# Interleaving an attention chunk's epilogue and compressed branch with main loops

## What was changed

Four pieces of work are moved, and their code is adapted.

- The tasks of a chunk are reordered: the window tasks of all heads first, then the selected tasks of all heads.
- The compressed branch (16 units) and the top-k (8 units, each one step for all 8 pairs of token tile and group) are issued between window tasks. It has its own `PTc` tiles (2) and PSUM bank `pC`, and all four token tiles of a head are evacuated in one round; `vc_aug` is cut from 129 to 128 columns so that four fit in a bank. The mask rows are copied from PSUM by VectorE instead of ScalarE.
- The epilogue's transposes, projection, row norm, residual and store become 22 units, issued between the selected tasks of the next chunk; those of the last chunk run after its loop. The normalisation of `att` into `attb` stays at the chunk's end.
- The two halves of the projection are summed in one bank (`attb` is scaled by the ratio of the two norms, from the new `ssq`), and VectorE evacuates it and `attT`. The residual is added in place in `ysb`, and `rnT` has 3 buffers.

```diff
+            PTc = Rot(k, p4, nc, "PTc", 2, [128, 512], BF16, with_dsem=False)
-            rnT = Rot(k, p4, nc, "rnT", 2, [128, 4, 512], BF16)
+            rnT = Rot(k, p4, nc, "rnT", 3, [128, 4, 512], BF16)
-            pW = [pst(f"pW{i}", [128, 512], F32, p4) for i in range(2)]
+            pW = [pst(f"pW{i}", [128, 512], F32, p4) for i in range(1)]
+            pC = pst("pC", [128, 512], F32, p4)
...
+            def make_cback(jc, rt, rtb):
+                units = []
+                def u_tr(half):
...
+                        k.op(DVE, lambda tl=tl, tl2=tl2: nc.vector.tensor_copy(out=attT[:, :, tl * 128:(tl + 1) * 128],
...
+                units.append(lambda: u_tr(0))
+                units.append(lambda: u_tr(1))
+                def u_mm(tl, half, part):
...
+                    if part == 0:
+                        for f in range(4):
+                            k.op(PE, lambda f=f: nc.tensor.matmul(pw[:, :], lhsT=rt[:, f, tl * 128:(tl + 1) * 128], rhs=wout[:, f, half * 512:(half + 1) * 512],
+                                                                  start=(f == 0), stop=False), reads=[rtb, wout_b], writes=[pwb])
+                    else:
+                        for f in range(4):
+                            k.op(PE, lambda f=f: nc.tensor.matmul(pw[:, :], lhsT=attT[:, f, tl * 128:(tl + 1) * 128], rhs=wout[:, 4 + f, half * 512:(half + 1) * 512],
+                                                                  start=False, stop=(f == 3)), reads=[attT_b, wout_b], writes=[pwb])
+                        k.op(DVE, lambda: nc.vector.tensor_scalar(out=yt[:, half * 512:(half + 1) * 512], in0=pw[:, :], scalar1=ssr[:, tt:tt + 1], scalar2=None, op0=ALU.mult),
+                             reads=[pwb, ssr_b], writes=[ytb])
+                def u_epi(tl):
...
+                    k.op(ACT, lambda: nc.scalar.activation(out=junk4[:], in_=yt[:], func=AF.Square, accum_out=s4[:, 0:1]), reads=[ytb], writes=[junk4_b, s4b])
+                    k.op(ACT, lambda: nc.scalar.activation(out=s4[:, 1:2], in_=s4[:, 0:1], func=AF.Sqrt, scale=1.0 / D, bias=EPS), reads=[s4b], writes=[s4b])
...
+                for tl in range(4):
+                    for half in range(2):
+                        for part in range(2):
+                            units.append(lambda tl=tl, half=half, part=part: u_mm(tl, half, part))
+                    units.append(lambda tl=tl: u_epi(tl))
...
                 for h in range(8):
-                    cur = cmp_S(h)
-                    if prev is not None:
-                        cmp_PV(h - 1, prev)
-                    prev = cur
-                cmp_PV(7, prev)
...
+                    pre.append(lambda h=h: u_cS(h))
+                    pre.append(lambda h=h: u_cPV(h))
+                for sidx in range(8):
+                    pre.append(lambda sidx=sidx: tk_stage(sidx))
-                for h in range(8):
-                    for br in (1, 2):
+                for br in (2, 1):
+                    for h in range(8):
...
+                pre_every = max(1, n_win // (len(pre) + 1))
+                cb_every = max(1, (n_sel - 2) // (len(cback) + 1)) if cback else 1
                 for i in range(len(tasks) + LOOK):
                     if i < len(tasks):
+                        if i == n_win:
+                            while pre:
+                                pre.pop(0)()
                         emit_S(tasks[i])
+                        if i < n_win:
+                            if pre and (i % pre_every == pre_every - 1):
+                                pre.pop(0)()
+                        else:
+                            if cback and ((i - n_win) % cb_every == cb_every - 1):
+                                cback.pop(0)()
                     if i - LOOK >= 0:
                         emit_PV(tasks[i - LOOK])
+                while cback:
+                    cback.pop(0)()
...
+                cback = make_cback(j, rt, rtb)
```

More of the change, by code:

```diff
@@ L220, in build @@
     addm_d = din("k_addm", [128, NT, 64])
-    ovl_d = din("k_ovl", [128, 2, 64], BF16)
+    ovl_d = din("k_ovl", [128, 2, 63], BF16)
     out_d = nc.dram_tensor("out", [S, D], F32, kind="ExternalOutput").ap()
@@ L272, in build @@
         ssr = sb("ssr", [128, NT], F32, mid)
+        ssq = sb("ssq", [128, NT], F32, mid)
         ssr_b = Buf("ssr")
@@ L513, in build @@
                  reads=[pstat_b], writes=[ssr_b])
-            k.op(ACT, lambda: nc.scalar.activation(out=ssr[:], in_=ssr[:], func=AF.Sqrt, scale=1.0 / 512, bias=EPS), reads=[ssr_b], writes=[ssr_b])
-            k.op(DVE, lambda: nc.vector.reciprocal(out=ssr[:], in_=ssr[:]), reads=[ssr_b], writes=[ssr_b])
+            k.op(ACT, lambda: nc.scalar.activation(out=ssq[:], in_=ssr[:], func=AF.Sqrt, scale=1.0 / 512, bias=EPS), reads=[ssr_b], writes=[ssr_b])
+            k.op(DVE, lambda: nc.vector.reciprocal(out=ssr[:], in_=ssq[:]), reads=[ssr_b], writes=[ssr_b])
         if upto <= 2:
@@ L523, in build @@
             cllo = sb("cllo", [128, 2, 8], F32, p4)
-            vc_aug = [sb(f"vca{g}", [128, 2, 129], BF16, p4) for g in range(2)]
+            vc_aug = [sb(f"vca{g}", [128, 2, 128], BF16, p4) for g in range(2)]
             cmp_b = Buf("cmp")
@@ L529, in build @@
                 k.dma(SP, cds, kcT[g][64:128, :], ce01_d, writes=[cmp_b])
-                k.dma(SP, cds, vc_aug[g][:, :, 65:129], ovl_d, writes=[cmp_b])
+                k.dma(SP, cds, vc_aug[g][:, :, 65:128], ovl_d, writes=[cmp_b])
                 k.op(DVE, lambda g=g: nc.vector.memset(vc_aug[g][:, :, 64:65], 1.0), writes=[cmp_b])
@@ L639, in build @@
             attT_b = Buf("attT")
-            rnT = Rot(k, p4, nc, "rnT", 2, [128, 4, 512], BF16)
+            rnT = Rot(k, p4, nc, "rnT", 3, [128, 4, 512], BF16)
             imp = sb("imp", [128, 4, 2, 64], F32, p4)
             imp_b = [Buf(f"imp{i}") for i in range(4)]
+            for i_ in range(4):
+                k.op(DVE, lambda i_=i_: nc.vector.memset(imp[:, i_, :, :], 0.0), writes=[imp_b[i_]])
             selbT = [sb(f"selbT{g}", [128, 512], BF16, p4) for g in range(2)]
@@ L647, in build @@
             smi = [0]
-            tk_a = sb("tk_a", [128, 64], F32, p4); tk_b_ = sb("tk_b", [128, 64], F32, p4)
-            tk8 = sb("tk8", [128, 16], F32, p4); tksel = sb("tksel", [128, 64], BF16, p4)
-            tk_buf = Buf("tk")
+            tk_a = sb("tk_a", [128, 8, 64], F32, p4); tk_b_ = sb("tk_b", [128, 8, 64], F32, p4)
+            tk8 = sb("tk8", [128, 8, 16], F32, p4); tksel = sb("tksel", [128, 8, 64], BF16, p4)
+            tk_bufs = [Buf(f"tk{u}") for u in range(8)]
             ssa = sb("ssa", [128, 8], F32, p4)
             ssa_b = Buf("ssa")
-            ysb = Rot(k, p4, nc, "ysb", 2, [128, D], F32, with_dsem=False)
+            ysb = Rot(k, p4, nc, "ysb", 2, [128, D], F32)
             xres = Rot(k, p4, nc, "xres", 2, [128, D], F32)
-            x1t = Rot(k, p4, nc, "x1t", 2, [128, D], F32)
             junk4 = sb("junk4", [128, D], BF16, p4)
@@ L665, in build @@
             pTT_b = Buf("pTT")
-            pW = [pst(f"pW{i}", [128, 512], F32, p4) for i in range(2)]
-            pW_b = [Buf(f"pW{i}") for i in range(2)]
+            pW = [pst(f"pW{i}", [128, 512], F32, p4) for i in range(1)]
+            pW_b = [Buf(f"pW{i}") for i in range(1)]
+            pC = pst("pC", [128, 512], F32, p4)
+            pC_b = Buf("pC")
             cnt = {"s": 0, "a": 0}
@@ L680, in small @@
                 return sm[:, 16 * i:16 * i + 16], sm_b[i]
+            att_written = set()
             def evac_group(pa, pab, stride, n, h, tl0, tt0, gate_idx, first, with_imp=False, g=None, first_in_group=False):
@@ L692, in evac_group @@
                     src = pa[:, i * stride:i * stride + 64]
+                    first = (h, tl) not in att_written
+                    att_written.add((h, tl))
                     if first:
@@ L699, in evac_group @@
                     if with_imp:
-                        idst = imp[:, tl, g, :]
-                        isrc = pa[:, i * stride + 65:i * stride + 129]
+                        idst = imp[:, tl, g, 1:64]
+                        isrc = pa[:, i * stride + 65:i * stride + 128]
                         if first_in_group:
@@ L731, in build, with nextW @@
             nxt_qs = load_qs(0)
+            wcnt = [0]
+            def nextW():
+                return pW[0], pW_b[0]
+            def make_cback(jc, rt, rtb):
+                units = []
+                def u_tr(half):
+                    for tl2 in range(2):
+                        tl = half * 2 + tl2
+                        for f in range(4):
+                            k.op(PE, lambda tl=tl, tl2=tl2, f=f: nc.tensor.transpose(out=pTT[:, (tl2 * 4 + f) * 128:(tl2 * 4 + f + 1) * 128], in_=attb[:, tl, f * 128:(f + 1) * 128], identity=ident[:]),
+                                 reads=[attb_b, ident_b], writes=[pTT_b])
+                    for tl2 in range(2):
+                        tl = half * 2 + tl2
```

(156 more changed lines are left out.)

## What the kernel has to compute

```python
sc = einsum('bgrqd,bgcd->bgrqc', qb, kc) - slopes * d_c        # compressed keys
p_c = softmax(where(d_c >= 0, sc, NEG));  o_c = p_c @ vc
imp = einsum('bgrqc,cj->bgqj', p_c, overlap)                   # importance of 64-token blocks
imp = where(forced, FORCED, where(visible, imp, NEG))
_, sel = top_k(imp, 16)
o_s = softmax(qb . k_s[sel] - slopes * d_s) @ v_s[sel]         # selected blocks
o_w = softmax(qb . k_w[window of 512] - slopes * d_w) @ v_w    # sliding window
att = gate0 * o_c + gate1 * o_s + gate2 * o_w
y = concat(rms_norm(rnn), rms_norm(att)) @ w_out
x = x + (1 + g1) * rms_norm(y)
```

## Where the time went without the edit

| what | value |
|---|---|
| median time | 4141.49 us (4140.04 to 4142.94) |
| profiled execution, its own time | 4143.06 us |
| its span (slowest core; the cores lie at 4127.0 to 4142.0) | 4142.0 us |
| busy PE / DVE / ACT over the span | 62% / 36% / 42% |
| first and last of the 8 normalisation steps at a chunk's end | 1324.1 and 2916.0 us |
| share of the chain that ended last, by engine | PE 41%, DVE 19%, ACT 14% |

### Its profile

How to read it: one execution, slowest core, us unless ns; L and a number is a source line. 1 busy time by engine, 2 the same in 40 slices (tenths; PEclk the granted TensorE clock), 3 DMA queues, 4 the chain that set the end, 5 groups by cost and what they waited for, 6 DMA issues and landing times.

```text
span 4142.0 us, 58329 instructions; the slowest of 8 cores (4127.0 to 4142.0 us)
## 1 busy us (share of the span) xinstructions
PE 2553.9 (62%) x17316; PEld 1399.9 (34%) x17316; DVE 1498.3 (36%) x4516; ACT 1736.9 (42%) x3375; POOL 158.5 (4%) x279
## 2 busy tenths in 40 slices
PE   4229951114704455565665758668468888888888
PEld 0224430001202223232333424334235555555554
DVE  0052253540026655545444352432313232323232
ACT  0252113630004456475766849669313333333332
POOL 1002310000000000000000000000100000000000
PEclk7559985555555677777787879889779999999999
DMA  9663211112050110102010010100570000000000
GB/s 132 152 219 138 88 61 66 56 44 40 26 137 2 55 57 1 57 1 57 1 57 1 1 57 2 47 1 2 102 122 32 31 31 31 31 31 31 31 31 21
DMA packets 89204, 216.07 MB, mean 52 GB/s; under 512 B 11521, under 2 KB 48513, under 8 KB 86657
## 3 DMA queue, kind: packets, MB, share of 16 engines
q0 software_dynamic: 50992, 99.35, 10.0%
q1 hardware_dynamic: 37906, 112.98, 9.3%
HBM read 185.82 MB, written 62.91 MB: 60 GB/s over the span
## 4 chain that ended last, share of the span: by engine, by line
PE 41%; DVE 19%; ACT 14%; issue 12%; DMA 11%; DVEq 1%; another core or an unknown queue 1%; ACTq 0%; SPq 0%; POOL 0%; POOLq 0%
PE pY L989 11%; PE pF L975 10%; ACT PT L822 8%; PE pz L411 5%; PE pS L819 4%; PE pc L575 3%; PE pA L838 3%; DMA xt<-x 2%; DMA adaw<-ada_w 2%; DVE PT L824 1%; DMA qw<-q_s 1%; DVE att L697 1%; DMA wf<-w_ff 1%; DVE att L694 1%; PE pW L883 1%
## 5 line engine op out<-in xcount | busy, mean ns | idle before, releaser
L822 ACT ACTIVATE PT<-pS,sllo 128x512 bf16<-128x512 f32 (+3 forms) x1632 | 856.4, 654 | 124.3 <-PE pA L838 46.3
L819 PE MATMUL pS<-qs,kTs 128*128 128x512 bf16 (+3 forms) x1152 | 465.3, 416 | 101.5 <-DVE qs L794 30.3
L975 PE MATMUL pF<-hT,wf 128*128 128x256 bf16 x4096 | 470.4, 275 | 53.5 <-ACT r L978 26.9
L989 PE MATMUL pY<-wf,aT 128*128 128x512 bf16 x2048 | 474.9, 396 | 20.3 <-DMA wf<-w_ff 18.7
L975 PEld LDWEIGHTS pF<-hT,wf 128*128 128x128 bf16 x4096 | 375.3, 98 | 149.4 <-issue 65.3
L824 DVE TENSOR_TENSOR PT<-PT,wm 128x512 bf16<-128x512 bf16 x736 | 218.1, 322 | 512.2 <-ACT PT L822 508.6
L838 PE MATMUL pA<-vs_aug,PT 128*128 128x65 bf16 x4224 | 338.4, 202 | 25.2 <-DVE PT L824 21.7
L838 PEld LDWEIGHTS pA<-vs_aug,PT 128*128 128x128 bf16 x4224 | 282.7, 103 | 175.8 <-issue 91.9
L978 ACT ACTIVATE r<-pF 128x256 f32<-128x256 f32 x512 | 194.7, 383 | 298.8 <-PE pF L975 269.2
L979 DVE TENSOR_TENSOR aT<-r 128x256 bf16<-128x256 f32 x512 | 217.6, 425 | 245.2 <-ACT r L978 237.1
L989 PEld LDWEIGHTS pY<-wf,aT 128*128 128x128 bf16 x2048 | 207.6, 102 | 281.5 <-issue 60.6
(11 more groups left out here) (170 smaller groups left out, 2758.5 us busy)
## 6 DMA issues: line engine op xcount, KB each, us to landing
xt<-x SPq DMA_DIRECT2D x64, 512.0 KB, 4.8
zr_s<-st POOLq DMA_DIRECT2D x64, 256.0 KB, 2.3
xres<-x SPq DMA_DIRECT2D x32, 512.0 KB, 4.2
x_s<-x1t POOLq DMA_DIRECT2D x32, 512.0 KB, 5.0
xin<-x_s SPq DMA_DIRECT2D x32, 512.0 KB, 3.9
out<-ot POOLq DMA_DIRECT2D x32, 512.0 KB, 4.5
adaw<-ada_w POOLq DMA_DIRECT2D x12, 1024.0 KB, 11.6
xr<-zr_s SPq DMA_DIRECT2D x4, 2048.0 KB, 8.1
```

Source lines behind the costliest of these rows:

```text
L819: k.op(PE, lambda: nc.tensor.matmul(ps[:, c0:c1], lhsT=kT[:, kt * 128:(kt + 1) * 128], rhs=qq[:, h, c0:c1], start=True, stop=True), reads= ...
L822: k.op(ACT, lambda: nc.scalar.activation(out=pt[:, c0:c1], in_=ps[:, c0:c1], func=AF.Exp, bias=sllo[:, h:h + 1]), reads=[psb, const_b], wr ...
L975: k.op(PE, lambda kk=kk, f=f, pf=pf: nc.tensor.matmul(pf[:, 0:CH], lhsT=wf1[:, kk, f * 128:(f + 1) * 128], rhs=ht2[:, kk, :], start=(kk == ...
L989: k.op(PE, lambda f=f, tl=tl, half=half, py=py: nc.tensor.matmul(py[:, :], lhsT=at[:, f, tl * 128:(tl + 1) * 128], rhs=wf2[:, f, half * 51 ...
```

## Measured

Change in run time: -6.6%.

The changed kernel is faster: the ratio to the kernel before is 0.9338, with a 95% interval of 0.9311 to 0.9366. The median of all 11 runs is 3915.61 us, but in six of them one die ran at a lower clock; the ratio leaves these out, and the profiled run, which was undisturbed, took 3864.33 us against 4143.06 us before.

What follows compares the result with a forecast made beforehand. ScalarE paces the main loop, VectorE the new window phase. Beside its selected tasks a chunk falls from 135 to 100 us: 245 us over seven boundaries, perhaps 15 first chunk, less 5 a chunk: 3915 us, range 3830 to 3995 us.

Steps and rivals of the forecast that it cites:

- The cause: Attention stage: compressed branch and top-k run under window tasks, epilogue under the next chunk's selected tasks; seven boundaries give 245 us.
- What a chunk cost before beside its selected tasks: Attention chunk before the change: 97 us between main loops plus 38 us of window tasks, 135 us.
- The window stretch with the norm: Merged window tasks, compressed branch and top-k: VectorE some 65 us busy, about 73 us with gaps, plus 10 us of norm.
- The selected tasks with the epilogue: Epilogue under the next chunk's selected tasks: ScalarE takes four row squares and eight table loads, with waits about 17 us.
- the allowance: Attention chunks: in-order queues lose some of the gain, say 5 us a chunk.
- The ends: First chunk gains perhaps 15 us; the last epilogue stays exposed.
- The way to the other side: Inserted units block in-order queues, nothing overlaps, six more table loads a chunk: about 4200 us; slower by over 2%, chance 0.02.

## Afterwards

### Why the prediction was right, and where its terms were off

The forecast was 3915 us, a gain of 226 us, with the reason that the compressed branch, the top-k and the epilogue would run under the main loops instead of between them. Direction, cause and range held. The kernel took 3863.3 us in its profile against 4142.0 us, ratio 0.9338: the gain is 279 us, and the terms that make the difference of 53 us can be named.

**The cause: right, and shown.** The gain comes from the overlap. With all the new code kept but every unit issued in series, the kernel took 4095.03 us, ratio 0.9884. So of the 6.6% gained, 5.5% is the interleaving and 1.2% the cheaper code. Putting the epilogue alone back in series gave ratio 0.9593, putting the compressed branch and top-k alone back gave 0.9606: each interleaving is worth about half, and their sum, 5.23%, is close to the 5.46% of both. The prediction had not divided the gain between them.

**What a chunk cost before beside its selected tasks: right.** It was put at 97 us between the main loops and 38 us of window tasks, 135 us. A selected task had been read as 0.586 us. The seven periods between chunk ends in the kernel before, less 0.586 us for each selected task, average 133.6 us.

**The window stretch with the norm: overestimated, and the largest miss.** The forecast was 10 us of norm and 73 us of window tasks with compressed branch and top-k, 83 us. Measured from the table load at the attention norm's square root to the first selected score it is 65.0 to 70.0 us in the seven chunks, 67.2 us on average, and 5.2 us go before that load (in the chunk after 1958.6 us, from the last Exp's end at 1953.4 us): 72.4 us, 10.6 us less. Windows of that chunk, from the table load to the end of the norm on VectorE and from there to the first selected score (length, busy time and instructions of TensorE, its weight loads, VectorE, ScalarE and GpSimd, granted clock, DMA share, GB/s):

```profile
1958.60:1963.00 4.40, 1.11 (x3) 0.56 (x4) 2.29 (x6) 4.05 (x6) 0.00 (x0) 0.50 1.07 299
1963.00:2026.00 63.00, 39.89 (x316) 22.86 (x315) 53.66 (x266) 38.16 (x76) 0.00 (x0) 0.71 0.01 3
```

The norm takes 5.2 + 4.4 = 9.6 us, as forecast. VectorE is the engine that fills the rest, as forecast, and its gaps of 9.3 us are near the 8 us that were allowed. The term that was too high is its busy time: 53.66 us, and not 65. Four parts of that are seen. The forecast's own terms, 22.4 + 15.9 - 4 + 19 + 10, make 63.3 us, which it rounded up to 65. The 22.4 us were VectorE's busy time from 2161 to 2191 us, and the first 2.7 us of that still belong to the epilogue (start us, us, line, operation, [idle before]):

```profile
2162.00 0.16 DVE L894 RECIPROCAL sm<-sm 128x1 f32<-128x1 f32 x1 [1.64 <-ACT sm L893]
2162.27 1.28 DVE L896 SCALAR_TENSOR_TENSOR ysb<-ysb,sm,C1row 128x1024 f32<-128x1024 f32 x1
2163.80 1.23 DVE L898 TENSOR_TENSOR x1t<-ysb,xres 128x1024 f32<-128x1024 f32 x1 [0.24 <-DVE ysb L896]
```

The masks of the window tasks measured 17.3 us against 19. And the top-k was taken over from a stage in which VectorE worked one dependent operation after another. Here is VectorE on one pair of token tile and group in the top-k of the kernel before:

```profile
2196.94 0.23 DVE L782 TENSOR_TENSOR tk_a<-imp,addm 128x64 f32<-128x64 f32 x1 [0.54 <-PE pTT L789]
2197.27 0.23 DVE L784 MAX8 tk<-tk_a 128x8 f32<-128x64 f32 x1
2197.60 0.09 DVE L785 MATCH_VALUE_LOAD tk_b<-tk,tk_a 128x8 f32 x1
2197.68 0.21 DVE L785 MATCH_REPLACE8 tk_b<-tk,tk_a 128x64 f32<-128x64 f32 x1
2197.99 0.23 DVE L786 MAX8 tk<-tk_b 128x8 f32<-128x64 f32 x1
2198.32 0.25 DVE L787 TENSOR_SCALAR tksel<-tk_a,tk 128x64 bf16<-128x64 f32 x1
```

And here are steps for all eight pairs in the kernel after:

```profile
1999.56 1.17 DVE L864 TENSOR_TENSOR tk_a<-imp,addm 128x64 f32<-128x64 f32 x8
...
2002.83 1.11 DVE L867 MAX8 tk<-tk_a 128x8 f32<-128x64 f32 x8
...
2006.33 1.11 DVE L871 MAX8 tk<-tk_b 128x8 f32<-128x64 f32 x8
...
2007.68 1.39 DVE L873 TENSOR_SCALAR tksel<-tk_a,tk 128x64 bf16<-128x64 f32 x8
```

A pair took 2.3 us in a chain, one operation every 0.33 us; eight independent operations of a step take 1.1 us, one every 0.14 us. The stretch from 2191 to 2217 us, from which the forecast took 15.9 us for the top-k, holds 13.1 us of the top-k's lines and the end of the compressed branch's evacuation. In the merged stretch after 1958.6 us the same lines, with the mask rows' copy that ScalarE did before (0.75 us), add up to 10.6 us. These four parts (1.7, 2.7, 1.7 and 2.5 us) are 8.6 of the 11.3 us; the rest was not traced to a line.

**The selected tasks with the epilogue: underestimated by 6 us a chunk, which the allowance nearly covers.** The added time was put at 17 us, for four squares (4.2 us), eight table loads (10.3 us) and waits; 5 us a chunk were set aside for losses in the in-order queues. From the first selected score to the next norm's load, less the tasks at 0.586 us and the same 5.2 us, it is 30.9 us in the chunk with 64 selected tasks, 23.8 and 24.1 us in the next two and 20 to 22 us in the four longer ones, 23.1 us on average. The table loads were sized right, and they are on the path: with the row norm's root left out, so that 56 of them go, the span fell by 70.2 us, against 56 x 1.283 = 71.8 us. Too low were the waits: 23.1 - 14.5 = 8.6 us a chunk, and not 2.5. They are longest where 22 units share 64 tasks: in that stretch of 73.6 us ScalarE is busy 53.06 us, and neither it nor TensorE (50.05 us) is full; there only 5.9 of the 10.3 us of table loads came back without the root. Which wait is the dearest there was not tried by a run.

**The ends.** The first chunk gained 17.4 us against 15. The exposed last epilogue, put at no change, costs 6 us more: its row squares start 8.8 to 9.9 us apart instead of 7.3. In the trace its projection, which has one PSUM bank instead of two, waits up to 3.4 us for VectorE to empty that bank, while VectorE is at the row norm before it; no run tried it with two banks.

Together, for each of seven boundaries: 10.6 us less in the window stretch, less 1.1 us by which the selected tasks exceeded 17 us and the allowance, less 1.4 us by which a chunk had cost less before, make 8.1 us, or 57 us; 2 us more in the first chunk and 6 us less at the end give the 53 us.

**The way to the other side: ruled out.** The prediction's strongest way to a slower kernel was that each inserted unit blocks the queues for its whole latency, nothing overlaps and six more table loads a chunk are added, about 4200 us. Even with nothing interleaved the kernel took 4095.03 us; interleaved, it lies 0.0546 of the time before below that. Its one true part is the table loads, which the interleaving brings and which cost some 70 of the us that it gains. They are eight more at each of the seven boundaries, and not six a chunk.

### What to carry to other kernels

Where stages run one after the other and none fills an engine, count what each engine must do in the merged stretch: the fullest engine's busy time plus a fifth was the length of the merged stretch here, 67 us for 56 us of VectorE. Cut chains into steps over independent units before interleaving them, and take the busy time of such a step from a stretch in which the engine has independent work. Look at what an inserted unit does to the state of the engine that sets the pace: four small Sqrt a chunk among the Exps cost two table loads each, and these came off the gain, some 70 us in all.

### What the runs showed of the hardware

Independent VectorE operations follow each other faster than their own length: `MAX8` on 128x64 is shown with 0.23 us, and eight of them took 1.11 us; in the chain of the kernel before, where each needs the one before it, operations of this size came every 0.33 us.

A switch of ScalarE's table cost the load alone. In the profile of the interleaved kernel, after the row sum was read at 2061.37 us the load started at 2061.44 us, and Sqrt followed 1.30 us later. The Trainium skill, "ScalarE: Activation LUTs", What ACT_TABLE_LOAD costs, gives 1283 ns for the load, with which the trace agrees, and adds a drain of about 1380 ns to every switch, 2.66 us in all. The trace shows no such drain here, and 56 switches at 2.66 us would be 149 us, where leaving out the root, and 56 switches with it, gave 70.2 us.

TensorE's granted clock, as a share of the higher of its two levels (1.2 and 2.4 GHz), differed between the stretches: 0.69 on average in the merged window stretch, where the engine was busy 41.00 of 67.40 us, and 0.91 under the selected tasks, where it was busy 103.93 of 137.80 us. What the lower clock cost in the window stretch was not tried by a run.
